# Hybrid decoder layer on eight cores: first two chunks by parts, row sums read later, three output banks, POOL work in another order

## The chip, the cores and the metric

The kernel runs on the 8 cores of one Trainium2 chip. Each core computes 128 of the 1024 output tokens. The metric is the device time of the slowest core in microseconds (us). In the rows, PE is TensorE, DVE is VectorE, ACT is ScalarE, POOL is GpSimd and SP is the engine whose queue issues nearly all DMAs.

## The reference

One layer with D = 1024 and S = 1024: `x + concat(A, B, C) @ w_out`, where all three read one projection of the normed input.

```python
h = rms_norm(x, norm_g)
proj = h @ w_in
(aq, ak, av, az, iq, ik, iw, pu, pz, gq, gk, gv, gg, gz) = split_columns(proj)
q = rms_norm(aq, att_q_gain) * 64 ** -0.5          # 6 heads x 64
k = rms_norm(ak, att_k_gain)
score = sum_h relu(iq_h . ik) * iw_h / 2           # 4 indexer heads, causal
ya = softmax over the top 256 keys by score of q.k, times v, times silu(az)
yb = pool_mixer(pu, pool_w, pool_scale) * silu(pz) # trailing windows 2, 4, 8, 16
glog = log_sigmoid(gg @ gla_w_gate + gla_b_gate) / 16
yc = rms_norm(gla_chunked(gq, gk, gv, glog), gla_out_gain) * silu(gz)
return x + concat(ya, yb, yc) @ w_out
```

## The kernel before

**Tiling.** Each core gets the 1024 tokens that end with its own 128, as 8 tiles of 128 (the last is its own), and D as K = 8 chunks of 128. fp32 products that need precision are made of two rounded parts: `hT_hi`, `hT_lo` of the input times its gain and `..._hi`, `..._lo` of each weight. `three` (line 406) issues hi x hi, hi x lo and lo x hi; each of its matmuls loads its own weights into TensorE.

**Stage A (PE lines 458 to 485).** For chunk k and tile t, bank t collects 468 columns (index key, gate input, index weight, key). ScalarE rounds x to `hT_hi` (lines 863, 868), VectorE subtracts for `hT_lo` (1083, 1091), ScalarE squares x and VectorE adds the squares into `sq_sum` (1098), and POOL splits the weights `w_a` (1326, 1327). After tile 3 of chunk 6, eight matmuls with a column of ones (line 478) put the row sums of squares into spare columns (from `SSC` = 480) of bank 7. VectorE reads them into `rtmp` (1103), and POOL raises them to -1/2 (`rstd`, 1345). ScalarE then keeps the tiles as `a_tok` (881). PE waits for `ms_ready` ahead of tile 7 of chunk 6, since that tile writes the bank that VectorE reads. After tile 3 of chunk 7 come `index_queries` (waits for the first `a_tok`) and the turning of the index keys.

**Scores and search (VectorE).** `dots` makes the indexer's products, ScalarE takes their relu, and VectorE adds four heads into `scores` (1137). A search of 31 rounds over bits then finds the 256th largest score (lines 1165 to 1178); into its rounds are woven `sum_late_keys` after round `SUM_AT` (kss 1144, ktmp 1146, then `k_summed`) and eight `norm_keys` (1157).

**Shared tiles and own chunks (PE).** 16 shared tiles `s` (8 with the weights `w_g`, 8 with `w_v`) alternate with 40 own chunks m, whose weights serve only the core's 128 tokens. Own chunks 0 to 7 use `w_aq` as it is with `hT_own` (line 498), the plain sum of the two parts for the own tile, made by POOL (1349). From m = 8 each chunk's weights go through a ring of three: SP loads `raw`, ScalarE rounds `own_hi` (901), POOL subtracts `own_lo` (1335). `own_chunk(m)` waits until POOL's counter `w_ready` says that it and everything ahead of it in POOL's order is done.

**What sets the order.** Every engine's order is written out by hand, so POOL does its list strictly in order: splits of all shared weights (the last four behind `a_made`, hT_own and `dots_added`), then in the loop over s the own_lo of that step, the gates' sums (`nl`), and at the end of step s the powers `key_norms` (1361, `rk`) that `NORMS_IN[s]` lists. `load_w(i)` on SP waits until weight i - 3 is split. SP issues `w_aq` behind the weights up to w_v chunk 4 and behind `a_made`.

**Output.** `out(first, end, half)` sums 512 columns a time into banks 2 and 3; VectorE adds x for three column ranges (`OUT_PARTS`, line 1310), of which the last two share bank 3, and SP stores each.

Of the kernel before, what the change touches and what calls it, by code (L numbers as in the profile page):

```python
# [19 lines left out]
P = 128  # L20
S = 1024
D = 1024
T = S // P
# [39 lines left out]
PIECES += [(k, 512 * half, 512 * half + 512) for k in range(1, K) for half in range(2)]  # L63
NORMS_IN = {1: (0, 1), 2: (2, 3), 3: (4, 5), 5: (6, 7)}
SUM_AT = 2
# [33 lines left out]
def program(nc, d):  # L99
    ctx = ExitStack()  # L100
    with ctx:
# [146 lines left out]
        first_x = [sem(f"first_x{n}") for n in range(FIRST)]  # L248
# [8 lines left out]
        x_squared, sq_added, ss_made, ms_ready, rstd_ready = (sem(n) for n in ("x_squared", "sq_added", "ss_made", "ms_ready", "rstd_ready"))  # L257
# [57 lines left out]
        def pieces(i):  # L315

            return FIRST // 2 * (i + 1) if i < 2 else FIRST + i - 1

        @block.sync
        def _(sp):  # L320
# [28 lines left out]
            for k in range(1, K):  # L349
                load_w(k)  # L350
                for half in range(2):
                    i = 2 * k + half
                    if i >= 8:
# [9 lines left out]
            load_to(shared_at(2, 5))  # L363
# [41 lines left out]
        def _(pe):  # L405
# [52 lines left out]
            for k in range(K):  # L458
                if k == 0:
                    pe.wait_ge(w0_split, 1)  # L460
                else:
                    pe.wait_ge(w_ready, k)
                for t in range(T):
                    if k == K - 2 and t == T - 1:
                        pe.wait_ge(ms_ready, 1)
                    if k == 0 and t % 2 == 0:
                        pe.wait_ge(hT_ready, t // 2 + 1)
                    elif t % 4 == 0:
                        pe.wait_ge(hT_ready, pieces(2 * k + t // 4))
                    last = three(bank[t][:, 0:WA], hT_hi[:, k, tiles(t)], hT_lo[:, k, tiles(t)], wa_hi[:, k, :], wa_lo[:, k, :],  # L470
                                 k == 0, k == K - 1)
                    if k == K - 1:
                        last.then_inc(a_made, 1)
                    if k == K - 2 and t == T // 2 - 1:
# [366 lines left out]
            out(0, 3, 1)  # L841
            pe.wait_ge(mix_c, 1)
            turn_mix(5, 8, 1)
            out(3, 5, 1)
            pe.wait_ge(mixT_kept, 2)
            out(5, 8, 0).then_inc(out_made, 1)
            out(5, 8, 1).then_inc(out_made, 1)

        @block.scalar
        def _(act):  # L850
# [13 lines left out]
            for i in range(2 * K):  # L864
                k, cols = i // 2, slice(512 * (i % 2), 512 * (i % 2) + 512)
                if k:
                    act.wait_ge(xT_in[i % 8], 16 if i < 10 else 32)
# [203 lines left out]
        def _(dve):  # L1071
# [13 lines left out]
            for i in range(2 * K):  # L1085
                k, half = i // 2, i % 2
                cols = slice(512 * half, 512 * half + 512)
                if k:
# [13 lines left out]
            dve.wait_ge(ss_made, 1)  # L1102
            vec.tensor_scalar(rtmp[:, :], bank[T - 1][:, SSC:SSC + T], 1.0 / D, EPS, ALU.mult, ALU.add).then_inc(ms_ready, 1)
# [203 lines left out]
            for first, end in OUT_PARTS:  # L1307
                n = first // 512
                dve.wait_ge(out_made, n + 1)
                vec.tensor_tensor(outb[:, first:end], bank[2 + n][:, first - 512 * n:end - 512 * n], x_own[:, first:end],  # L1310
# [3 lines left out]
        def _(pool):  # L1314
# [31 lines left out]
            for i in range(2 * K, 2 * K + 4):  # L1346
# [160 lines left out]
```

## Time and profile before

| | us |
|---|---|
| median of 3 runs | 220.27 (219.71 to 237.16) |
| the profiled execution | 219.73 |
| its span on the slowest core | 218.0 (cores 217.2 to 218.0) |
| PE busy | 209.3 |
| VectorE busy | 150.6 |
| POOL busy | 118.6 |
| ScalarE busy | 103.7 |
| DMA | 31.28 MB |

The span goes from the first to the last instruction; the time of an execution also holds what lies around it. Busy time says how much an engine works, and not whether anyone waits for it: a wait costs only where the waiting engine's own work sets the end. A row of the timeline gives start, duration, engine, line, operation, and in brackets how long the engine was idle before it and what released it.

### The profile page before, as it was taken

The page shows a single profiled execution, that of the slowest core. Times are in us where ns is not written, and L with a number is a line of the kernel's source. Part 1 is how long each engine was busy: PE and PEld are TensorE (multiplying, and loading weights), DVE is VectorE, ACT ScalarE, POOL GpSimd, SP SyncE. Part 2 cuts the span into 40 slices and gives each one's busy share as a digit, 9 for nine tenths or more (in the row PEclk, how much of TensorE's full clock was granted, in tenths as well). Part 3 has the DMA queues.
Part 4 walks back from the last instruction along what each step waited for, and adds up shares of the span by engine and source line. Part 5 has one row for each costly group of instructions (what it writes and reads, how often), then busy time and mean ns, then how long its engine had stood idle before and what let it go on. Part 6 is the DMA issues. An engine that isn't in the chain of part 4 may idle for free.

```text
span 218.0 us, 3771 instructions; the slowest of 8 cores (217.2 to 218.0 us)
## 1 busy us (share of the span) xinstructions
PE 209.3 (96%) x1393; PEld 178.5 (82%) x1393; DVE 150.6 (69%) x308; ACT 103.7 (48%) x196; POOL 118.6 (54%) x121
## 2 busy tenths in 40 slices
PE   7989999999999999899999999999999999999994
PEld 5878888978687989799988899898878879987541
DVE  2299999657789999999999999994237372222102
ACT  5494484343545498553638437666082505220100
POOL 0289929578808299999989648796901000000200
PEclk9999999999999999999999999999999999999999
DMA  5899797304682315341343434236799999130002
GB/s 135 204 334 276 205 293 203 81 9 102 140 260 73 80 45 145 88 128 51 99 130 114 144 103 125 63 101 120 241 171 254 327 293 350 57 93 6 0 0 96
DMA packets 16434, 31.28 MB, mean 143 GB/s; under 512 B 2336, under 2 KB 8608, under 8 KB 16160
## 3 DMA queue, kind: packets, MB, share of 16 engines
q1 hardware_dynamic: 16272, 31.04, 50.4%
q8 instruction: 11, 0.18, 0.4%
q14 instruction: 7, 0.06, 0.1%
q10 hardware_dynamic: 144, 0.00, 0.0%
HBM read 30.51 MB, written 0.52 MB: 142 GB/s over the span
## 4 chain that ended last, share of the span: by engine, by line
PE 53%; DVE 17%; POOL 16%; issue 6%; DMA 3%; ACT 2%; SPq 1%; DVEq 0%; ACTq 0%; POOLq 0%
PE ps L410 8%; PE ps L745 8%; DVE sq_sum L1098 7%; PE ps L412 7%; PE ps L411 7%; POOL own_lo L1335 7%; PE ps L819 6%; POOL rk L1361 4%; DMA x_raw<-in_xT 3%; PE ps L640 3%; PE ps L726 3%; PE ps L710 2%; DVE relus L1150 2%; POOL nl L1366 2%; POOL nl L1375 2%
## 5 line engine op out<-in xcount | busy, mean ns | idle before, releaser
L1335 POOL TENSOR_TENSOR own_lo<-raw,own_hi 128x512 fp32r<-128x512 f32 (+2 forms) x32 | 43.2, 1366 | 10.5 <-ACT own_hi L901 10.0
L1150 DVE TENSOR_SCALAR_CACHE_REDUCE relus<-scores,cand 128x1024 uint8<-128x1024 f32 x32 | 40.6, 1269 | 0.0
L901 ACT ACTIVATE own_hi<-raw 128x512 fp32r<-128x512 f32 (+2 forms) x32 | 18.7, 592 | 17.5 <-DMA raw<-in_w_own 8.9
L410 PE MATMUL ps<-wa_hi,hT_hi 128*128 128x468 f32 x64 | 24.7, 387 | 1.0 <-DVE hT_lo L1091 0.6
L411 PE MATMUL ps<-wa_lo,hT_hi 128*128 128x468 f32 x64 | 24.3, 380 | 0.0
L412 PE MATMUL ps<-wa_hi,hT_lo 128*128 128x468 f32 x64 | 24.1, 376 | 0.0
L1434 POOL TENSOR_SCALAR gtmp<-gss 128x4 f32<-128x4 f32 x1 | 0.2, 193 | 40.2 <-ACT osq L1065 40.2
L410 PE MATMUL ps<-wg_hi,hT_hi 128*128 128x288 f32 x64 | 20.6, 322 | 0.3
L410 PE MATMUL ps<-wv_hi,hT_hi 128*128 128x288 f32 x64 | 18.9, 296 | 0.5 <-PE ps L412 0.3
L411 PE MATMUL ps<-wg_lo,hT_hi 128*128 128x288 f32 x64 | 18.9, 295 | 0.0
L411 PE MATMUL ps<-wv_lo,hT_hi 128*128 128x288 f32 x64 | 18.9, 295 | 0.0
L412 PE MATMUL ps<-wv_hi,hT_lo 128*128 128x288 f32 x64 | 18.9, 295 | 0.0
L412 PE MATMUL ps<-wg_hi,hT_lo 128*128 128x288 f32 x64 | 18.9, 295 | 0.0
L1098 DVE TENSOR_TENSOR sq_sum<-sq_sum,x_sq 128x512 f32<-128x512 f32 x14 | 18.0, 1288 | 0.0
L410 PE MATMUL ps<-own_hi,hT_hi 128*128 128x512 f32 (+3 forms) x40 | 15.2, 381 | 1.1 <-POOL own_lo L1335 1.1
L410 PEld LDWEIGHTS ps<-wa_hi,hT_hi 128*128 128x128 f32 x64 | 12.3, 192 | 4.0 <-POOL wa_lo L1327 1.0
L1091 DVE SCALAR_TENSOR_TENSOR hT_lo<-x_raw,norm_g,hT_hi 128x512 fp32r<-128x512 f32 x14 | 12.9, 924 | 2.5 <-ACT hT_hi L868 2.5
L412 PE MATMUL ps<-own_hi,hT_lo 128*128 128x512 f32 (+3 forms) x40 | 14.2, 356 | 0.0
L411 PE MATMUL ps<-own_lo,hT_hi 128*128 128x512 f32 (+3 forms) x40 | 14.2, 355 | 0.0
L410 PEld LDWEIGHTS ps<-wg_hi,hT_hi 128*128 128x128 f32 x64 | 12.0, 188 | 2.5 <-issue 1.8
L412 PEld LDWEIGHTS ps<-wa_hi,hT_lo 128*128 128x128 f32 x64 | 12.2, 190 | 1.6
L410 PEld LDWEIGHTS ps<-wv_hi,hT_hi 128*128 128x128 f32 x64 | 12.0, 188 | 1.7 <-issue 1.3
(232 smaller groups left out, 523.1 us busy)
## 6 DMA issues: line engine op xcount, KB each, us to landing
raw<-in_w_own SPq DMA_DIRECT2D x16, 256.0 KB, 2.8
wo<-in_w_out SPq DMA_DIRECT2D x8, 512.0 KB, 8.6
x_raw<-in_xT SPq DMA_DIRECT2D x14, 256.0 KB, 5.6
xu_first<-in_x SPq DMA_DIRECT2D x8, 256.0 KB, 6.7
raw<-in_w_a SPq DMA_DIRECT2D x8, 234.0 KB, 5.0
raw<-in_w_own SPq DMA_DIRECT2D x8, 224.0 KB, 2.9
w_aq<-in_w_own SPq DMA_DIRECT2D x2, 768.0 KB, 8.2
raw<-in_w_gv SPq DMA_DIRECT2D x8, 192.0 KB, 2.5
```

What stands on the lines that cost most here:

```text
L410: mm(out, a_hi, b_hi, start=start, stop=False, **more)
L411: mm(out, a_hi, b_lo, start=False, stop=False, **more)
L412: return mm(out, a_lo, b_hi, start=False, stop=stop, **more)
L640: last = mm(bank[6 + hh][:, tiles(2 * i, 2)], qT[rows, p, :], kT[rows, p, tiles(4 * half + 2 * i, 2)], start=True, stop=True)
L745: last = mm(bank[2 * half + c // 2][:, (c % 2) * GKW:(c % 2 + 1) * GKW], xu[i % XRAW][:, tiles(c)], ed[:, t, :], start=(n == 0 and c % 2 = ...
L819: last = mm(bank[2 + half], turned, wo[:, k, cols], start=(k == 0), stop=(k == K - 1))
L901: run(own_hi[m % RING][:, 0:own_width(m)], raw[:, i % RAW, 0:own_width(m)], ACT.Copy).then_inc(own_rounded, 1)
L1091: vec.scalar_tensor_tensor(out=hT_lo[:, k, cols], in0=x_raw[:, i % 8, :], scalar=norm_g[:, k:k + 1], in1=hT_hi[:, k, cols].bitcast(F32), o ...
L1098: vec.tensor_tensor(sq_sum[:, cols], sq_sum[:, cols], x_sq[:, i % 2, :], ALU.add).then_inc(sq_added, 1)
L1150: link(vec.tensor_scalar(out=seen[:, 0:S], in0=scores[:, :], scalar1=threshold, scalar2=None, op0=op, op1=ALU.add, accum_out=cnt[:, :]))
L1335: gp.tensor_tensor(own_lo[m % RING][:, 0:width], raw[:, own_at(m) % RAW, 0:width], own_hi[m % RING][:, 0:width].bitcast(F32), ALU.subtract ...
L1361: gp.tensor_tensor(rk[:, cols], ktmp[:, cols], neghalf[:, cols], ALU.pow).then_inc(rk_ready, 1)
```

## The change

1. Chunk 0 and chunk 1 of stage A go by parts: for a group of tiles first all hi x hi products, then all hi x lo, then all lo x hi, each with its own wait. Groups are tiles 0-1, 2-3, 4-5, 6-7 for chunk 0, and 0-1, 2-3, 4-7 for chunk 1. The first half of x for chunk 1 arrives, is rounded and is subtracted in two pieces of 256.
2. `ms_ready` is waited for ahead of tile 7 of chunk 7, and VectorE reads the row sums when tile 7 of chunk 6 is added (`tile_added`).
3. The output's three column ranges get a bank each (2, 3, 4).
4. POOL splits the last four chunks of `w_v` before it waits for `a_made`, hT_own and the scores; SP loads them ahead of `w_aq`.
5. `SUM_AT` is 1, and `NORMS_IN` puts six of the eight powers at step 1 and two at step 2.

```diff
-PIECES += [(k, 512 * half, 512 * half + 512) for k in range(1, K) for half in range(2)]
-NORMS_IN = {1: (0, 1), 2: (2, 3), 3: (4, 5), 5: (6, 7)}
-SUM_AT = 2
+PIECES += [(1, 0, 256), (1, 256, 512), (1, 512, 1024)] + [(k, 512 * half, 512 * half + 512) for k in range(2, K) for half in range(2)]
+NORMS_IN = {1: (0, 1, 2, 3, 4, 5), 2: (6, 7)}
+SUM_AT = 1
...
-            load_to(shared_at(2, 5))
+            load_to(shared_at(2, K - 1) + 1)
...
+            def by_parts(k, first, end):
+                group = [(bank[t][:, 0:WA], hT_hi[:, k, tiles(t)], hT_lo[:, k, tiles(t)]) for t in range(first, end)]
+                if k == 0:
+                    pe.wait_ge(w0_rounded, 1)
+                    pe.wait_ge(hi_ready, first // 2 + 1)
+                else:
+                    pe.wait_ge(w_ready, k)
+                    pe.wait_ge(hi_ready, FIRST + first // 2 + 1 if first < 4 else pieces(3))
+                for out, h_hi, _ in group:
+                    mm(out, h_hi, wa_hi[:, k, :], start=(k == 0), stop=False)
                 if k == 0:
                     pe.wait_ge(w0_split, 1)
-                else:
-                    pe.wait_ge(w_ready, k)
+                for out, h_hi, _ in group:
+                    mm(out, h_hi, wa_lo[:, k, :], start=False, stop=False)
+                pe.wait_ge(hT_ready, first // 2 + 1 if k == 0 else (FIRST + first // 2 + 1 if first < 4 else pieces(3)))
+                for out, _, h_lo in group:
+                    mm(out, h_lo, wa_hi[:, k, :], start=False, stop=False)
...
+            for k in range(2, K):
+                pe.wait_ge(w_ready, k)
                 for t in range(T):
-                    if k == K - 2 and t == T - 1:
+                    if k == K - 1 and t == T - 1:
                         pe.wait_ge(ms_ready, 1)
...
+                    if k == K - 2 and t == T - 1:
+                        last.then_inc(tile_added, 1)
...
-            def out(first, end, half):
-                cols = slice(512 * half, 512 * half + 512)
+            def out(first, end, part):
+                cols = slice(*OUT_PARTS[part])
...
-                    last = mm(bank[2 + half], turned, wo[:, k, cols], start=(k == 0), stop=(k == K - 1))
+                    last = mm(bank[2 + part][:, 0:cols.stop - cols.start], turned, wo[:, k, cols], start=(k == 0), stop=(k == K - 1))
...
             out(0, 3, 1)
+            out(0, 3, 2)
...
             out(5, 8, 1).then_inc(out_made, 1)
+            out(5, 8, 2).then_inc(out_made, 1)
...
             dve.wait_ge(ss_made, 1)
+            dve.wait_ge(tile_added, 1)
...
-            for i in range(2 * K, 2 * K + 4):
+            for i in range(2 * K, 3 * K):
                 split(i)
             pool.wait_ge(a_made, T)
...
-            pool.wait_ge(dots_added, IH)
-            for i in range(2 * K + 4, 3 * K):
-                split(i)
```

**POOL, from the middle of the w_v splits to the fourth own_lo.** `wv_hi`, `wv_lo` are the halves of one split, `rk` the powers for the key norms, `own_lo` 128x448 the own chunks from 8 on. Before:

```order
L1349 TENSOR_TENSOR hT_own<-hT_hi,hT_lo 128x1024 [waits a_made]
L1326 TENSOR_SCALAR wv_hi<-raw 128x288 [waits w_in2,dots_added]
L1327 TENSOR_TENSOR wv_lo<-raw,wv_hi 128x288 [waits pool_done]
...
L1355 TENSOR_TENSOR qgain<-qgain,kgain 128x64 [waits const_in]
L1361 TENSOR_TENSOR rk<-ktmp,neghalf 128x6 [waits k_summed] x2
L1335 TENSOR_TENSOR own_lo<-raw,own_hi 128x448 [waits own_rounded]
L1361 TENSOR_TENSOR rk<-ktmp,neghalf 128x6 [waits k_summed] x2
L1335 TENSOR_TENSOR own_lo<-raw,own_hi 128x448 [waits own_rounded]
L1375 TENSOR_TENSOR nl<-nl,sp_r 128x768 [waits sp_kept]
```

Now:

```order
L1367 TENSOR_SCALAR wv_hi<-raw 128x288 [waits w_in2]
L1368 TENSOR_TENSOR wv_lo<-raw,wv_hi 128x288 [waits pool_done]
L1390 TENSOR_TENSOR hT_own<-hT_hi,hT_lo 128x1024 [waits a_made]
L1393 TENSOR_TENSOR qgain<-qgain,kgain 128x64 [waits const_in]
L1399 TENSOR_TENSOR rk<-ktmp,neghalf 128x6 [waits k_summed] x6
L1376 TENSOR_TENSOR own_lo<-raw,own_hi 128x448 [waits own_rounded]
L1399 TENSOR_TENSOR rk<-ktmp,neghalf 128x6 [waits k_summed] x2
L1376 TENSOR_TENSOR own_lo<-raw,own_hi 128x448 [waits own_rounded]
L1413 TENSOR_TENSOR nl<-nl,sp_r 128x768 [waits sp_kept]
```

All splits now stand ahead of hT_own, none waits for `dots_added`, and six powers stand ahead of the first own_lo where two stood.

**PE at its start.** Before, by tile:

```order
L410 MATMUL ps<-wa_hi,hT_hi 128x468 [waits hT_ready,w0_split]
L411 MATMUL ps<-wa_lo,hT_hi 128x468
L412 MATMUL ps<-wa_hi,hT_lo 128x468
L410 MATMUL ps<-wa_hi,hT_hi 128x468
L411 MATMUL ps<-wa_lo,hT_hi 128x468
```

Now, by parts of two tiles:

```order
L474 MATMUL ps<-wa_hi,hT_hi 128x468 [waits hi_ready,w0_rounded]
L474 MATMUL ps<-wa_hi,hT_hi 128x468
L478 MATMUL ps<-wa_lo,hT_hi 128x468 [waits w0_split]
L478 MATMUL ps<-wa_lo,hT_hi 128x468
L481 MATMUL ps<-wa_hi,hT_lo 128x468 [waits hT_ready]
```

The first matmul no longer waits for the split of the weights or for hT_lo; they are waited for two and four matmuls later.

## Rows read from the trace of the kernel before

**Rows 1.** The page, sections 1 and 2: busy us (share) xinstructions, and granted clock.

```profile
PE 209.3 (96%) x1393; PEld 178.5 (82%) x1393; DVE 150.6 (69%) x308; ACT 103.7 (48%) x196; POOL 118.6 (54%) x121
...
PEclk9999999999999999999999999999999999999999
```

**Rows 2.** Waits of PE: engine and line, releaser, total us, times, longest.

```profile
PE ps L410 <- POOL own_lo L1335: 1.1, 2, 0.9
```

**Rows 3.** Timeline, PE, chunks 0, 1: start, duration, operation, [idle before, releaser].

```profile
5.70 0.73 PE L410 MATMUL ps<-wa_hi,hT_hi 128*128 128x468 f32 x1
...
12.18 0.46 PE L410 MATMUL ps<-wa_hi,hT_hi 128*128 128x468 f32 x1 [0.58 <-DVE hT_lo L1091]
```

**Rows 4.** Timeline, 38 to 48 us, around the row sums.

```profile
38.89 1.29 DVE L1098 TENSOR_TENSOR sq_sum<-sq_sum,x_sq 128x512 f32<-128x512 f32 x1
...
40.32 1.86 PE L478 MATMUL ps<-ones,sq_sum 128*128 128x1 f32 x16
...
44.44 0.16 DVE L1103 TENSOR_SCALAR rtmp<-ps 128x8 f32<-128x8 f32 x1
...
44.66 0.48 PE L410 MATMUL ps<-wa_hi,hT_hi 128*128 128x468 f32 x1 [0.46 <-DVE rtmp L1103]
...
44.75 1.66 POOL L1345 TENSOR_TENSOR rstd<-rtmp,neghalf 128x8 f32<-128x8 f32 x1 [3.41 <-DVE rtmp L1103]
...
46.44 2.35 ACT L881 ACTIVATE a_tok<-ps,rstd 128x468 f32<-128x468 f32 x4 [4.24 <-POOL rstd L1345]
...
47.94 0.28 PE L410 MATMUL ps<-wiq_hi,hT_hi 128*128 128x256 f32 x1
```

**Rows 5.** Timeline, 55 to 66 us, around hT_own.

```profile
55.73 0.43 POOL L1326 TENSOR_SCALAR wv_hi<-raw 128x288 fp32r<-128x288 f32 x1
56.25 0.80 POOL L1327 TENSOR_TENSOR wv_lo<-raw,wv_hi 128x288 fp32r<-128x288 f32 x1
57.00 2.35 POOL L1349 TENSOR_TENSOR hT_own<-hT_hi,hT_lo 128x1024 f32<-128x1024 f32 x1
...
59.47 1.28 DVE L1137 SCALAR_TENSOR_TENSOR scores<-relus,iw,valid 128x1024 f32<-128x1024 f32 x1
...
62.96 2.68 DVE L1137 SCALAR_TENSOR_TENSOR scores<-relus_late,iw,scores 128x1024 f32<-128x1024 f32 x2 [0.82 <-ACT relus_late L907]
...
65.69 2.10 PE L498 MATMUL ps<-w_aq,hT_own 128*128 128x384 f32 x6
```

**Rows 6.** Tile w_aq: its two transfers of 768 KB, issued at 54.96.

```profile
DMA to landing us min/median/max: 7.2/8.2/9.2
```

**Rows 7.** Timeline, VectorE, an operation with two inputs while POOL makes own_lo.

```profile
139.42 1.85 DVE L1192 SCALAR_TENSOR_TENSOR relus<-relus,need 128x1024 f32<-128x1024 f32 x1
```

**Rows 8.** Timeline, 69 to 85 us, VectorE's search and POOL's powers.

```profile
69.39 1.27 DVE L1150 TENSOR_SCALAR_CACHE_REDUCE relus<-scores,cand 128x1024 uint8<-128x1024 f32 x1
...
72.96 1.75 DVE L1144 TENSOR_REDUCE kss<-ksq_late 128x24 f32<-128x1536 f32 x1
...
75.02 2.63 POOL L1361 TENSOR_TENSOR rk<-ktmp,neghalf 128x6 f32<-128x6 f32 x2 [3.85 <-DVE ktmp L1146]
77.62 1.15 POOL L1335 TENSOR_TENSOR own_lo<-raw,own_hi 128x448 fp32r<-128x448 f32 x1
...
82.41 1.85 POOL L1375 TENSOR_TENSOR nl<-nl,sp_r 128x768 f32<-128x768 f32 x1
```

**Rows 9.** Timeline, PE, first matmuls of own chunks 8, 10 and 11.

```profile
81.02 0.37 PE L410 MATMUL ps<-own_hi,hT_hi 128*128 128x448 f32 x1
...
86.18 0.37 PE L410 MATMUL ps<-own_hi,hT_hi 128*128 128x448 f32 x1
...
89.84 0.47 PE L410 MATMUL ps<-own_hi,hT_hi 128*128 128x448 f32 x1 [0.91 <-POOL own_lo L1335]
```

**Rows 10.** Timeline, the output's last matmuls (PE) and last additions (VectorE).

```profile
207.90 7.03 PE L819 MATMUL ps<-wo,mixT 128*128 128x512 f32 x16
...
214.97 0.76 DVE L1310 TENSOR_TENSOR outb<-ps,x_own 128x256 f32<-128x256 f32 x2 [1.81 <-PE ps L819]
```

More of the change, by code:

```diff
@@ L247, in program @@
         xT_in = [sem(f"xT_in{i}") for i in range(8)]
-        first_x = [sem(f"first_x{n}") for n in range(FIRST)]
+        first_x = [sem(f"first_x{n}") for n in range(FIRST + 2)]
         w0_rounded, w0_split = sem("w0_rounded"), sem("w0_split")
@@ L256, in program @@
         hi_ready, hT_ready, w_ready, own_rounded = (sem(n) for n in ("hi_ready", "hT_ready", "w_ready", "own_rounded"))
-        x_squared, sq_added, ss_made, ms_ready, rstd_ready = (sem(n) for n in ("x_squared", "sq_added", "ss_made", "ms_ready", "rstd_ready"))
+        x_squared, sq_added, ss_made, tile_added, ms_ready, rstd_ready = (
+            sem(n) for n in ("x_squared", "sq_added", "ss_made", "tile_added", "ms_ready", "rstd_ready"))
         a_made, a_kept, b_made, b_kept, iq_made, iq_kept = (
@@ L315, in pieces @@
         def pieces(i):
-            return FIRST // 2 * (i + 1) if i < 2 else FIRST + i - 1
+            return 2 * i + 2 if i < 3 else i + 4
         @block.sync
@@ L352, in _ @@
                     i = 2 * k + half
+                    if i == 2:
+                        for n in (FIRST, FIRST + 1):
+                            _, first, end = PIECES[n]
+                            sp.dma_start(x_raw[:, i, first:end], d["xT"][P:2 * P, first:end]).then_inc(first_x[n], 16)
+                        continue
                     if i >= 8:
@@ L844, in _ @@
             out(3, 5, 1)
+            out(3, 5, 2)
             pe.wait_ge(mixT_kept, 2)
@@ L865, in _ @@
                 k, cols = i // 2, slice(512 * (i % 2), 512 * (i % 2) + 512)
-                if k:
-                    act.wait_ge(xT_in[i % 8], 16 if i < 10 else 32)
+                if i == 2:
+                    for n in (FIRST, FIRST + 1):
+                        _, first, end = PIECES[n]
+                        act.wait_ge(first_x[n], 16)
+                        run(hT_hi[:, 1, first:end], x_raw[:, 2, first:end], ACT.Copy, scale=norm_g[:, 1:2]).then_inc(hi_ready, 1)
+                elif k:
+                    act.wait_ge(xT_in[i % 8], 16 if i < 10 or i == 10 else 32)
                     run(hT_hi[:, k, cols], x_raw[:, i % 8, :], ACT.Copy, scale=norm_g[:, k:k + 1]).then_inc(hi_ready, 1)
@@ L1087, in _ @@
                 cols = slice(512 * half, 512 * half + 512)
-                if k:
+                if i == 2:
+                    for n in (FIRST, FIRST + 1):
+                        _, first, end = PIECES[n]
+                        dve.wait_ge(hi_ready, n + 1)
+                        vec.scalar_tensor_tensor(out=hT_lo[:, 1, first:end], in0=x_raw[:, 2, first:end], scalar=norm_g[:, 1:2],
+                                                 in1=hT_hi[:, 1, first:end].bitcast(F32), op0=ALU.mult, op1=ALU.subtract).then_inc(hT_ready, 1)
+                elif k:
                     dve.wait_ge(hi_ready, pieces(i))
@@ L1306, in _ @@
             dve.wait_ge(res_in, 16)
[L1307 to L1310, printed above, removed]
+            for part, (first, end) in enumerate(OUT_PARTS):
+                dve.wait_ge(out_made, part + 1)
+                vec.tensor_tensor(outb[:, first:end], bank[2 + part][:, 0:end - first], x_own[:, first:end],
                                   ALU.add).then_inc(out_added, 1)
```

12 lines of the change are left out of this document (7 added, 5 removed).

## The prediction

> **What bounds the kernel now.** I read the head of the page first: TensorE (PE) is busy for 209.3 of 218.0 us [rows 1], so only something that moves PE's own timeline moves the end. The table of waits comes next: what PE waits for longest after its start is GpSimd's (POOL's) second halves of the own weights, own_lo, 1.1 us in two waits, the longer 0.9 [rows 2]. Then the timeline, place by place. PE's other visible stops ahead of 100 us are 0.58 ahead of the second chunk [rows 3] and 0.46 for the mean squares [rows 4]. So the whole sum of what can be won is near 2.5 us, about 1%, and what has to be watched is work that the change puts into POOL's queue ahead of something that PE reads.
>
> **The start (k = 0 and 1 by parts, smaller pieces).** The same 48 matmuls and weight loads are issued, in another order, so no TensorE work is added. The first can start when the warm-up is out, about 0.5 us ahead of 5.70, and most of the 0.58 at 12.18 goes [rows 3]. Added are one DMA issue on SP's queue (0.4 us, so everything behind it is issued 0.4 later), one small ScalarE and one small VectorE operation. I cost these at nothing or at most 0.3 us on the sum chain below, because VectorE and POOL run in step there. PE would reach the row sums (k = 6, after tile 3) 1.0 us early, at 39.3. But the row sums need the last sq_sum, and VectorE ends that at 38.89 + 1.29 = 40.18; PE starts them at 40.32 today [rows 4]. VectorE's chain of 14 pairs keeps its length, so **of 1.0 us some 0.1 is kept**: the next late thing is the sum of squares.
>
> **Row sums read later.** The wait of 0.46 (with the restart 0.6) at 44.66 goes. The new order is: row sums 1.7, four tiles of 3 matmuls (44.66 to 47.94 is 5 tiles, so 0.64 a tile: 2.55), the end of the last (modelled, 0.2 more), then rtmp 0.16, rstd on POOL 1.66, first a_tok on ScalarE 2.35/4 = 0.59 [rows 4]. That is 40.25 + 1.7 + 2.55 + 0.2 + 2.4 + hand-offs 0.2 = 47.3; PE has four more tiles meanwhile and is there at 47.1. It waits 0.2 in a new place and starts the index queries at 47.3 instead of 47.94. **Gain so far 0.6.** Bounds: 0.2 (sum chain 0.3 late and hand-offs doubled) and 1.0 (nothing late).
>
> **The last four w_v splits moved up.** They take about 0.43 + 0.80 each when alone (the two halves of one at 55.73 and 56.25 [rows 5]). Before, POOL does hT_own at 57.00 for 2.35, then rests until the scores are done, and hT_own is ready 6 us before PE wants it at 65.69 [rows 5]. Now four splits stand ahead of it, and so do three DMAs on SP ahead of w_aq. Alone they would take 57.3 to 62.5 and hT_own would end near 64.9: no cost. They aren't alone. From 59 to 65.7 VectorE adds the four heads to the scores, each operation with two inputs of 1024. While POOL works, such an operation takes 1.85 instead of 1.28 [rows 5, 7], and POOL is held the same way. I step it through: splits 21 to 23 have six POOL operations, scores four VectorE ones, taking turns from 58.9, with a pause of VectorE for PE's later dots (62.4). The scores end at about 65.5 (65.67 before: the gain of 0.6 is used up); the last split ends at 66.7, hT_own at 69.1. PE wants it at 65.1 and gets it at 69.1: **PE is 3.4 us later than today's 65.69.** The Trainium skill ("SBUF — State Buffer", Who interferes with whom) says that a VectorE instruction with two SBUF inputs and a GpSimd one that reads SBUF block each other, whoever starts first holding the shared ports for the whole instruction. [rows 7] agrees in kind: 0.57 is added to 1.28. Taken at its full word, each scores operation would stand behind a whole POOL operation of 0.80 rather than 0.57, four times 0.23 more: hT_own at 70.0 and the sum at 222.5, where the row's figure gives 221.6. w_aq is issued when split 20 is done, near 59 instead of 54.96; it lands 7.2 to 9.2 us after [rows 6], its first half at about 66.3, inside hT_own's wait.
>
> **Key norm powers moved up, sums one round earlier.** The late key sums are read after round 1 of the search, 1.8 us earlier (two rounds lie between 69.39 and 72.96 [rows 8]); so the powers rk can start at 75.02 - 1.8 = 73.2, or 0.2 to 0.7 later with the scores. But in front of own_lo(8) there are now six of them, not two: 6 x 1.31 = 7.9, and own_lo 1.15, so it is ready at 82.1 to 82.8 instead of 78.8. Two more powers (2.6) and own_lo(9): 85.9 to 86.5. Then nl 1.85 and own_lo(10): 89.1 to 89.7 [rows 8]. PE uses 8 at 81.02 and 10 at 86.18, a step of 2.58 a chunk, and 11 at 89.84 after its wait of 0.91 [rows 9]. If PE came on time it would wait 1.3, then 1.2, then 0.5, and reach 11 at 92.2 to 92.5. Coming 3.4 late from hT_own, it reaches 8 at 84.4, finds everything ready, and reaches 11 at 89.84 + 3.4 - 0.9 = 92.3. **Both roads lead to the same place: 2.5 us later at own chunk 11.** That makes the figure firmer than either step; they aren't added. Behind it POOL has four powers fewer and PE is later, so the second wait for own_lo (1.1 - 0.9 = 0.2 [rows 2]) goes. The split of w_v itself buys nothing behind the scores: POOL idles 3.85 us today before the powers [rows 8].
>
> **Output in three banks.** 512 columns take 7.03/16 = 0.43 per pass, 384 take 2.10/6 = 0.33 [rows 5, 10]: time goes with columns, so two of 256 cost what one of 512 does (bound: 0.3 more for eight extra weight loads, on the path). The last 256 columns are added when PE ends, the 256 before them while it still works: one of two additions leaves the end, 0.76/2 = 0.4 [rows 10]. **Gain 0.4.**
>
> **Sum** against the profiled execution (219.73 us, span 218.0): 219.73 + 3.4 - 0.9 - 0.2 - 0.4 = 221.6; the start's 0.6 is inside the 3.4. The runs have the median 220.27 and the lowest 219.71, so the profiled one is like the lowest. Within this case the price of the crowd at hT_own (0 if splits finish ahead of the scores, up to 5) is floored by the powers' queue, hence 220.4 to 222.9.
>
> **Rivals.**
> - *The gains survive.* POOL gets through splits between VectorE's pauses and ktmp comes so early (by 71.5) that own_lo(8) is ready at 80.5. Then 0.6 at the start, 0.9 + 0.2 of own_lo waits and 0.4 at the end are won: 217.6. Against it: round 1 ends where the scores end plus 5.4, and six powers are 7.9 whatever else happens. For it: PE has almost no slack anywhere else, and the start's stops are real.
> - *It evens out.* The scores keep their start, the power queue costs 1.3 at own chunk 8, and ring refills catch up because SP has loaded further ahead: 219.7, plus or minus 0.5.
> - *Slower than I forecast.* hT_own slips to 70.5 (POOL loses every turn), a stop of PE over 4 us, and its granted clock, full (2.4 GHz) in every slice [rows 1], falls. The first matmul after the start took 0.73 against 0.46 later [rows 3]; if PE runs the next 4 us at the lower of its levels, 1.2 GHz, it loses 2. Then 219.73 + (70.5 - 65.69) - 0.9 - 0.2 - 0.4 + 2 = 225.0. It decides where hT_own comes after 70 and the clock drops in PE's stop; no stop here is as long. The Trainium skill ("TensorE: Matmul & The Clock Gate", What's actually happening) says that an idle TensorE is throttled to half and warms up again when busy; nothing in this trace shows it after the start.
>
> **Chances.** Forecast 0.55 (221.6), gains survive 0.2 (217.6), evens out 0.12, slower 0.13 (225.0). The range 217.5 to 223.6 holds the first three but for their edges and leaves out most of the last. A measurement of this kernel tells 2% (4.4 us) from no change: faster by more 0.02, within 0.91, slower by more 0.07 (above 224.7).
>
> **What would show it.** Right: PE's waits show 3 to 4 us in all for hT_own, w_aq and own_lo, where today it is 1.1; POOL busy through 57 to 69; scores of 1.8 to 1.9; six rk in a row near 73; the first PE wait for hT_lo and that for rtmp gone, a short one for a_tok or sq_sum in their place; one VectorE addition after PE's end. Wrong: hT_own ended before 66 together with own_lo(8) before 81; then the faster rival holds. A lower PEclk digit near 66 means the slower one.

## The result, and the profile after

The changed kernel takes **225.09 us** (median of 4 runs, 224.66 to 225.92) against 220.17 for the kernel before in the same batch of runs: ratio 1.0235, 95% interval 1.0194 to 1.0277. It is slower, and 3.5 us above the forecast of 221.6, outside the range.

From the page of the changed kernel, the span, TensorE's line and two of the lines in 40 slices (a digit is tenths of a slice; PEclk is the granted clock):

```profile
span 223.2 us, 3811 instructions; the slowest of 8 cores (218.9 to 223.2 us)
...
PE 213.2 (96%) x1409; PEld 183.9 (82%) x1409; DVE 148.0 (66%) x309; ACT 103.8 (47%) x197; POOL 120.6 (54%) x121
...
PE   7999999999977999999999999999999999999995
...
PEclk9999999999995599999999999999999999999999
```

Two digits of PEclk are 5, where [rows 1] shows 9 throughout. TensorE is busy for 3.9 us more, with 16 more matmuls and no other work added: it is busy longer because it is slower. In front of the two slices PE stops. The table of waits of core 0 (waiting, releaser, total us, times, longest):

```profile
PE ps L525 <- POOL hT_own L1390: 3.0, 1, 3.0
PE ps L424 <- DVE nl L1112: 1.3, 1, 1.3
```

No own_lo stands there, where [rows 2] had 1.1 us. POOL on that core (start, duration, line, operation):

```profile
59.87 1.35 POOL L1367 TENSOR_SCALAR wv_hi<-raw 128x288 fp32r<-128x288 f32 x1
61.30 1.68 POOL L1368 TENSOR_TENSOR wv_lo<-raw,wv_hi 128x288 fp32r<-128x288 f32 x1
...
66.06 2.35 POOL L1390 TENSOR_TENSOR hT_own<-hT_hi,hT_lo 128x1024 f32<-128x1024 f32 x1
...
73.01 7.79 POOL L1399 TENSOR_TENSOR rk<-ktmp,neghalf 128x6 f32<-128x6 f32 x6 [4.32 <-DVE ktmp L1188]
84.84 1.16 POOL L1376 TENSOR_TENSOR own_lo<-raw,own_hi 128x448 fp32r<-128x448 f32 x1 [4.04 <-ACT own_hi L936]
```

The last two splits (rounding and subtraction) take 1.35 and 1.68 beside the scores, against about 0.43 and 0.80 alone [rows 5]; hT_own ends at 68.41, where before it was ready over 6 us ahead of PE. The granted clock of each core in this profile:

```profile
core 0: 223.2 us, clock 0.977
core 1: 222.4 us, clock 0.985
core 2: 218.9 us, clock 1.000
core 3: 219.0 us, clock 1.000
core 4: 221.7 us, clock 0.985
core 5: 221.0 us, clock 0.992
core 6: 220.4 us, clock 0.992
core 7: 219.0 us, clock 1.000
```

The span goes with the clock. Core 0 and core 2 leave the stop together, and PE's next groups read (core 0 first, then core 2):

```profile
68.47 4.21 PE L525 MATMUL ps<-w_aq,hT_own 128*128 128x384 f32 x6 [2.97 <-POOL hT_own L1390]
72.61 1.66 PE L568 MATMUL ps<-wg,ggT 17*128 17x192 f32 x16
```

```profile
68.40 2.20 PE L525 MATMUL ps<-w_aq,hT_own 128*128 128x384 f32 x6 [3.67 <-POOL hT_own L1390]
70.53 0.93 PE L568 MATMUL ps<-wg,ggT 17*128 17x192 f32 x16
...
91.56 0.37 PE L416 MATMUL ps<-own_hi,hT_hi 128*128 128x448 f32 x1
```

The same six matmuls take 4.21 us on core 0 and 2.20 on core 2. The table by stretches of core 0 (us, PE busy, granted clock, DMA share, GB/s):

```profile
61.00:65.00 4.00, 4.00 (x43) 1.00 0.99 232
65.00:68.40 3.40, 0.50 (x4) 0.87 0.96 305
68.40:72.00 3.60, 3.53 (x6) 0.50 0.28 98
72.00:76.00 4.00, 4.00 (x25) 0.50 0.00 0
76.00:80.00 4.00, 4.00 (x20) 0.78 0.00 0
80.00:84.00 4.00, 4.00 (x28) 1.00 0.00 0
```

0.50 is 1.2 GHz. Own chunk 8 starts at 88.29 on core 0 and at 83.82 on core 2: with nearly the same end of the stop (68.47 and 68.40), the clock alone costs core 0 4.4 us. Over four runs, 32 core executions, the mean span is 218.91 at full clock (11 of them), 220.28 at 0.992 (9), 222.18 at 0.985 (5) and 223.26 at 0.977 (7). In the next batch of runs 88 core executions of the kernel before were all at 0.997 or more, mean 217.62. The time of a run is its slowest core's span plus about 1.7, so one core that loses the clock is enough.

In some executions, of the kernel before as well, one die (cores 0 to 3 or 4 to 7) or both ran at a lower clock for nearly the whole span (so its 237.16), and what follows counts only the other runs and, core by core, only the other dies.

### The profile page after: what moved, and what is told of

The parts are those of the page before. It is cut to its first block, busy times and chain, and to the rows that moved or that the text cites. A ratio compares the mean times of both kernels' runs of the same rounds, so it can differ in the third digit from the quotient of the medians.

```text
span 223.2 us, 3811 instructions; the slowest of 8 cores (218.9 to 223.2 us)
## 1 busy us (share of the span) xinstructions
PE 213.2 (96%) x1409; PEld 183.9 (82%) x1409; DVE 148.0 (66%) x309; ACT 103.8 (47%) x197; POOL 120.6 (54%) x121
## 4 chain that ended last, share of the span: by engine, by line
PE 78%; POOL 9%; DVE 4%; DMA 4%; issue 2%; SPq 1%; ACT 0%; DVEq 0%; POOLq 0%
PE ps L416 15%; PE ps L417 14%; PE ps L418 14%; PE ps L772 7%; PE ps L846 6%; PE ps L525 4%; POOL wv_lo L1368 3%; PE ps L667 3%; DMA x_raw<-in_xT 3%; PE ps L753 3%; PE ps L737 2%; POOL wv_hi L1367 2%; PE ps L837 1%; DMA raw<-in_w_v 1%; PE ps L580 1%
## 5 line engine op out<-in xcount | busy, mean ns | idle before, releaser
L1376 POOL TENSOR_TENSOR own_lo<-raw,own_hi 128x512 fp32r<-128x512 f32 (+2 forms) x32 | 42.0, 1322 | 18.8 <-ACT own_hi L936 18.7
L416 PE MATMUL ps<-wg_hi,hT_hi 128*128 128x288 f32 x64 | 21.4, 334 | 0.3
L416 PE MATMUL ps<-wa_hi,hT_hi 128*128 128x468 f32 x48 | 18.3, 381 | 0.6 <-DVE hT_lo L1132 0.6
L417 PE MATMUL ps<-wa_lo,hT_hi 128*128 128x468 f32 x48 | 18.1, 377 | 0.0
L418 PE MATMUL ps<-wa_hi,hT_lo 128*128 128x468 f32 x48 | 17.9, 374 | 0.0
L1139 DVE TENSOR_TENSOR sq_sum<-sq_sum,x_sq 128x512 f32<-128x512 f32 x14 | 14.9, 1064 | 0.0
L416 PEld LDWEIGHTS ps<-wg_hi,hT_hi 128*128 128x128 f32 x64 | 12.5, 195 | 2.9 <-issue 2.5
L1270 DVE CUSTOM_DVE_ANT_0 prob<-ps,valid 128x512 f32<-128x512 f32 x8 | 5.2, 689 | 13.6 <-PE ps L667 13.6
L1132 DVE SCALAR_TENSOR_TENSOR hT_lo<-x_raw,norm_g,hT_hi 128x512 fp32r<-128x512 f32 x13 | 13.8, 1059 | 0.0
L417 PEld LDWEIGHTS ps<-wg_lo,hT_hi 128*128 128x128 f32 x64 | 12.5, 195 | 0.7 <-issue 0.3
```

What stands on the lines that cost most here:

```text
L416: mm(out, a_hi, b_hi, start=start, stop=False, **more)
L417: mm(out, a_hi, b_lo, start=False, stop=False, **more)
L418: return mm(out, a_lo, b_hi, start=False, stop=stop, **more)
L1132: vec.scalar_tensor_tensor(out=hT_lo[:, k, cols], in0=x_raw[:, i % 8, :], scalar=norm_g[:, k:k + 1], in1=hT_hi[:, k, cols].bitcast(F32), o ...
L1139: vec.tensor_tensor(sq_sum[:, cols], sq_sum[:, cols], x_sq[:, i % 2, :], ALU.add).then_inc(sq_added, 1)
L1376: gp.tensor_tensor(own_lo[m % RING][:, 0:width], raw[:, own_at(m) % RAW, 0:width], own_hi[m % RING][:, 0:width].bitcast(F32), ALU.subtract ...
```

## The experiments

**Theory:** the late hT_own stops PE, and the clock that falls behind the stop makes most of the loss. **Rivals:** POOL's powers make it; or the clock is a symptom, and the late copy costs the same without it. The table gives for each kernel how many of its core executions were under full clock (wherever the clock fell), and the mean span of those at full clock, with that of the kernel before in the same batch (for the changed kernel: in the next batch). The kernel before differs by up to 0.35 between batches, so kernels of different batches are best compared by their differences to it.

| kernel | median us | under full clock | mean span at full clock (before) |
|---|---|---|---|
| changed | 225.09 | 21 of 32 | 218.91 (217.62) |
| splits_back | 221.51 | 5 of 32 | 218.44 (217.62) |
| powers_back | 227.08 | 28 of 32 | 219.95 (217.62) |
| both_back | 219.83 | 7 of 80 | 216.76 (217.62) |
| kept_warm | 222.76 | 7 of 32 | 219.13 (217.62) |
| own_copy_first | 222.35 | 7 of 56 | 218.67 (217.97) |
| start_only | 220.04 | 5 of 80 | 217.51 (217.97) |
| late_sums_only | 220.77 | 0 of 80 | 218.36 (217.97) |
| three_and_no_wait | 220.1 | 3 of 96 | 217.45 (217.97) |
| sums_read_early | 220.40 (one run) | 4 of 36 | 216.93 (217.68) |
| shorter_stop | 226.66 (one run) | 10 of 20 | 219.18 (217.68) |
| seven_ahead | 224.12 | 14 of 28 | 219.96 (217.73) |
| warm_and_seventh | 221.76 (one run) | 0 of 36 | 219.55 (217.73) |
| sums_at_seventh | 218.78 (one run) | 0 of 36 | 216.64 (217.68) |
| tuned_again / tuned_repeat | 218.47 / 218.79 | 0 of 76 | 216.27 / 216.61 (217.68 / 217.73) |
| tuned_third | 217.98, 218.91 | 0 of 36 | 215.68 (217.73) |

### Which edit costs

**splits_back**: the last four splits and SP's loads as before.

```diff
-            for i in range(2 * K, 3 * K):
+            for i in range(2 * K, 2 * K + 4):
                 split(i)
             pool.wait_ge(a_made, T)
...
+            pool.wait_ge(dots_added, IH)
+            for i in range(2 * K + 4, 3 * K):
+                split(i)
```

> The changed kernel with the last four w_v splits and their loads put back behind the scores; powers, start, row sums and output as changed. My theory (late hT_own is what stops PE, and the stop lets the granted clock fall): PE no longer stops ahead of own chunk 0, the clock stays 1.00 on every core. What is left is the queue of six powers ahead of own_lo(8): PE waits about 1.5 us at own chunk 8, 1.2 at 9, 0.5 at 10 and reaches 11 near 91.4: 220.7 us (220.2 to 221.5). Rival (the powers cost nothing): 217.6. Rival (the clock falls for another reason, such as the start by parts): some cores still under 1.00 and 222 to 225.

Measured 221.51, ratio 1.007 (1.0051 to 1.0089), 3.6 us less than the changed kernel. The stop at hT_own is gone, and waits for own_lo are there instead:

```profile
PE ps L416 <- POOL own_lo L1376: 2.2, 3, 1.0
```

Six powers (7.79 us) stand ahead of own_lo(8). Their price at full clock is the difference to both_back: 218.44 - 216.76 = 1.7.

**powers_back**: NORMS_IN and SUM_AT of the kernel before, the splits early.

> The changed kernel with SUM_AT = 2 and the powers where they were; w_v splits still ahead of hT_own. My theory: the stop of 3 to 4 us ahead of own chunk 0 stays as it is, since hT_own does not depend on the powers, and with it the fall of the clock on some cores: 225 us (223.5 to 226), like the changed kernel. Rival (the powers are the cause of the loss): 220 or less.

227.08, ratio 1.0313: 2 us worse than the changed kernel, where no difference was expected. PE waits 0.5 to 0.8 for own_lo again, and 28 of 32 core executions lose the clock, not 21. Why more of them do stays open: the stops, 2.62 to 3.30, are no longer than in the changed kernel.

**both_back**: both undone; start, later row sums and three banks stay.

> The changed kernel with w_v splits and powers both as before: only the start by parts, the late row sums and the output in three banks are left. My theory: no stop, clock 1.00, gain 0.3 to 0.6 at the start and 0.4 at the end, and the old wait of 0.9 at own chunk 11 grows by what PE has gained, since POOL there is bound by the scores and not by PE: 219.3 (218.8 to 219.7). If POOL follows PE there, 218.7. Rival (the start's 1.0 us is kept in full): 218.2.

219.83, ratio 0.9992 (0.9962 to 1.0021). At full clock it gains 0.86 us a core, near the 1.0 that the forecast's small terms (0.6 and 0.4) give together, but 7 of 80 core executions lose clock, and the slowest of eight gives the gain back. So **without the two moves of POOL work no loss is left**. At full clock they cost 1.7 (powers alone), 3.2 (splits alone, from only four core executions) and 2.15 together: their costs don't add up, as the forecast said.

### Is it the clock, or the stop

**kept_warm**: 24 discarded matmuls while PE waits for hT_own.

```diff
                 if b == AQ:
+                    if m == 0:
+                        for _ in range(24):
+                            mm(bank[2][:, 0:WB], hT_hi[:, 0, tiles(0)], wg_hi[:, 0, :], start=True, stop=True)
                     pe.wait_ge(h_own_ready, 1)
```

> The changed kernel with 24 matmuls of 288 columns, whose result is thrown away, put into PE's stop ahead of own chunk 0 (3.2 us of work, into a bank that the chunk clears after). It prices the clock alone: hT_own still ends near 68.4. My theory (stop 3 us plus a fallen clock of up to 4.4 us on the worst core): all cores at 1.00, every core's span near the 218.9 to 219.0 of the cores that kept the clock: 220.7 us (220.3 to 221.5). Rival (cores are slow for another reason than the idle PE): 224 to 225.

222.76, ratio 1.0117: 2.3 us less than the changed kernel, from matmuls that compute nothing. PE on core 0, with the stretch behind:

```profile
64.92 3.32 PE L524 MATMUL ps<-wg_hi,hT_hi 128*128 128x288 f32 x24
68.10 2.20 PE L528 MATMUL ps<-w_aq,hT_own 128*128 128x384 f32 x6
```

```profile
65.00:68.40 3.40, 3.40 (x26) 1.00 0.93 273
68.40:72.00 3.60, 3.60 (x28) 1.00 0.08 29
```

The copy comes just as late, the clock stays, the six matmuls take 2.20. The mean at full clock (219.13) is near that of the changed kernel (218.91): what changed is the clock. It stayed 2 us above what was expected. About 1 us of that is a second place where a clock falls, at 40 to 48 us (below: 221.76 without it); most of the rest is that the expectation took the mean core for the slowest.

**own_copy_first**: hT_own ahead of the last four splits, which still run beside the scores.

> The changed kernel with POOL's own copy hT_own put ahead of the last four w_v splits (which still don't wait for the scores), loads issued at SP in their old place. hT_own then ends at about 57, as in splits_back, and the splits run beside the scores as in the changed kernel, so this takes the stop at hT_own away and leaves the contention. Theory (stop and clock fall are the whole loss): PE does not wait at hT_own, the clock keeps 1.00 on 27 or so of 32 core executions, and as the scores are 1 us later than in splits_back the powers and own_lo(8) are later by about 0.5: mean span at 1.00 of 218.9, median 221.9 (221.2 to 222.6). Rival (the four splits between count and powers in the old place cost more than their contention): under splits_back's 221.51, at 220.5.

222.35; at full clock 218.67. hT_own ends at 59.2, no core stops at it, and at full clock it is only 0.24 us better than the changed kernel (0.6 by the differences to the kernel before), because the waits for own_lo (2.2) come instead. The stop's time was indeed not added to the powers'; what it did add was the clock.

**shorter_stop** (only the last subtraction behind hT_own) and **seven_ahead** (one whole split behind it) were to shorten the stop.

> The changed kernel, but the last of the eight w_v pairs is divided: its rounding stays ahead of hT_own, its subtraction comes behind. hT_own then starts and ends some 1.6 us earlier (one subtraction measured 0.8 to 1.67 there), so PE's stop at it, 2.65 to 3.71 us in the changed kernel, becomes 1.0 to 2.1 us. It tells whether a shorter stop keeps the clock. Theory A (it is the length of the stop that loses the clock, up to some length nothing is lost): no core falls at hT_own, mean span at 1.00 unchanged near 218.9 (the stop was spent against the own_lo wait later), median 222.2 (221.6 to 222.9), as kept_warm's 222.76. Theory B (any stop there risks it, the length does not matter): 10 or more of 32 core executions lose clock at 65 to 80 us, and the median is 224 to 225.

> The changed kernel with seven of the last eight w_v splits ahead of hT_own and the eighth behind it. hT_own starts 2.1 to 3.1 us earlier (a pair measured 1.9 to 3.1 beside the scores) but now itself runs beside the scores, where it measured 3.2 in shorter_stop: it ends at 65.6 to 67, and PE's stop is 0.3 to 1.6 us. Theory A (short stops keep the clock): none of the core executions falls at 65 to 80 us, some 5 of 32 dip at the row sums, mean span at 1.00 218.9, median 222.0 (221.4 to 222.6). Theory B (any stop there risks it): 10 or more of 32 fall, 224.

Both shortened the stop less than expected on most cores, since hT_own now runs beside the scores itself and takes 3.2 to 3.35 there, not 2.35: PE waits 2.2 to 2.9 on five cores of shorter_stop's profile and 0.9 on three, 2.4 on five of seven_ahead's and 0.9 on one. Half of the core executions lost clock. In the profile of seven_ahead cores 3 and 4 stop alike (core 3 first, the stretch behind it, then core 4):

```profile
67.93 3.65 PE L525 MATMUL ps<-w_aq,hT_own 128*128 128x384 f32 x6 [2.45 <-POOL hT_own L1390]
```

```profile
68.00:72.00 4.00, 4.00 (x18) 0.64 0.48 138
```

```profile
67.71 2.20 PE L525 MATMUL ps<-w_aq,hT_own 128*128 128x384 f32 x6 [2.45 <-POOL hT_own L1390]
```

```profile
68.00:72.00 4.00, 4.00 (x31) 1.00 0.37 115
```

Equal stops of 2.45, and one core loses the clock where the other keeps it. In the changed kernel the cores that lost it had stopped for 2.65 to 3.71, those that kept it for 2.81 to 3.67. The short stops tell more. None of the four cores that waited 0.89 to 0.93 for hT_own lost the clock there, but these cores then waited 1.94 or 1.95 for own_lo(8), and behind that wait three of the four lost it. Core 1 of seven_ahead, the wait and the stretches around it:

```profile
86.01 0.47 PE L416 MATMUL ps<-own_hi,hT_hi 128*128 128x448 f32 x1 [1.94 <-POOL own_lo L1376]
```

```profile
84.00:88.00 4.00, 2.06 (x11) 0.88 0.22 55
88.00:92.00 4.00, 4.00 (x22) 0.69 0.37 99
```

In the profiles of splits_back and own_copy_first PE waited up to 1.0 for own_lo on all eight cores, in the kernel before 1.2 or 1.3 for hT_lo at chunk 1 on three, and none fell there. So the runs favour B with a bound: stops of 1.9 us and more risk the clock, on some cores. Where between 1.3 and 1.9 the risk begins, and what makes one core fall and another not, stays open.

### The second place where a clock falls

In both_back and start_only some cores fall with no stop at hT_own at all; of the changed kernel's profile core 4 falls here too, besides its fall behind hT_own. **start_only** is the start by parts and the later row sums alone, **late_sums_only** the later row sums in the kernel before.

> The changed kernel's start by parts with smaller x pieces, and its later row sums; output, w_v splits, powers and the count's step as in the kernel before. Theory A (the clock dips at 40 to 48 us come with the start by parts): about a tenth of the core executions under 1.00, at 1.00 a mean span of 217.1 (both_back's 216.76 and 0.4 for the output), median 220.2 (219.3 to 221). If the output in three banks were the cause of the dips, none would show here and the median would be 219.0.

> The kernel before with the row sums' result read later (after the last tile of the second last chunk is added, PE's wait for it a chunk later), and nothing else. It tells where the clock dips at 40 to 48 us come from. Theory A (the start by parts brings PE to the row sums 0.5 to 1.1 us ahead of the last sq_sum, and the wait and the 1-column products together lose the clock): no dip here, all 32 core executions at 1.00, mean span 217.1 (the 0.5 us at the index queries), median 219.7 (219.3 to 220.1). Theory B (the dip is the later reading's): 3 to 8 of 32 core executions under 1.00, median 220 to 221.

start_only 220.04 (ratio 0.9981, 0.9957 to 1.0005), 5 of 80 under full clock; late_sums_only 220.77 (1.0009, 0.9991 to 1.0027), 0 of 80. Core 4 of start_only, the row sums, the index queries and the stretches between:

```profile
40.24 1.95 PE L505 MATMUL ps<-ones,sq_sum 128*128 128x1 f32 x16 [0.43 <-DVE sq_sum L1136]
...
49.23 0.39 PE L416 MATMUL ps<-wiq_hi,hT_hi 128*128 128x256 f32 x1 [0.30 <-ACT a_tok L913]
```

```profile
40.00:44.00 4.00, 3.76 (x22) 0.79 0.29 74
44.00:48.00 4.00, 4.00 (x17) 0.78 0.02 6
```

A wait of 0.43 for the last sq_sum and then 1.7 us of one-column products come ahead of the fall; the stretch to the index queries takes 8.99 instead of 7.33. In the ten profiles that have the start by parts with the products after the fourth tile, 18 cores at full clock waited 0.37 to 1.24 for sq_sum and 10 of them fell; of the 60 others none fell there.

**sums_at_seventh** is both_back with the products moved behind the seventh tile. Their result is read only behind the eighth anyway.

```diff
-                    if k == K - 2 and t == T // 2 - 1:
+                    if k == K - 2 and t == T - 2:
```

> both_back (start by parts, row sums read later, three banks, nothing else) with the row sums' eight products after the seventh tile of the second last chunk, not after the fourth; their result is read only after the eighth tile anyway. PE comes to them 1.9 us later, when sq_sum is ready on every core. Theory A (the clock dips at 40 to 48 us come from PE's wait of 0.4 to 0.6 us for sq_sum followed by the 1-column products): the wait is gone, no core execution under 1.00 (both_back: 7 of 80), mean span 216.7, the median falls from both_back's 219.83 to 219.2 (218.7 to 219.6). Theory B (the 1-column products alone do it, or the start's other waits): as many dips as before, 219.8.

0 of 36 under full clock, mean 216.64, its one run 218.78 beside 219.69 to 220.08 of the kernel before. Over all kernels: with the start by parts and the sums after the fourth tile, 16 of 196 core executions fell (both_back, start_only, sums_read_early); after the seventh tile none of 184; with the start of the kernel before 10 of 636. The products stay as they were and PE's wait ahead of them is gone, so the wait belongs to most of the falls. It isn't needed for every one. Core 6 of sums_at_seventh's profile ran at 0.81 from 12 us on, and came to the products without a wait; they and the stretches around them:

```profile
44.69 2.18 PE L505 MATMUL ps<-ones,sq_sum 128*128 128x1 f32 x16
```

```profile
44.00:46.00 2.00, 2.00 (x15) 0.81 0.00 0
46.00:48.00 2.00, 2.00 (x10) 0.62 0.03 8
48.00:50.00 2.00, 2.00 (x7) 0.50 0.02 4
```

There the clock fell from 0.81 to 0.50 behind the one-column products alone.

**warm_and_seventh** takes both places from the changed kernel.

> The changed kernel with kept_warm's 24 discarded products ahead of hT_own and the row sums' products after the seventh tile (as in sums_at_seventh). Both stops in which a core's clock was seen to fall are filled or gone. Theory (the clock is the whole of what the forecast missed): every core execution at 1.00, mean span 219.1 as kept_warm's cores at 1.00, the worst of eight 0.7 above, median 221.4 (220.9 to 221.8), the 221.6 that the sum gave. Rival (the worst of eight comes from starts and transfers that differ by core, not from the clock): 222.5, no better than kept_warm's 222.76.

Every core execution at 1.00, and its one run took 221.76. **That is within 0.2 of the 221.6 that was forecast: the clock is what the sum lacked.** The nearness is in part luck: its cores at full clock are 1.8 above the kernel before, those of the changed kernel 1.3, where the sum had 1.9.

### The small terms

**sums_read_early**: both_back with the row sums read as before. **three_and_no_wait**: three banks and SUM_AT = 1 on the kernel before.

> both_back with the row sums read as in the kernel before (no wait for the eighth tile at DVE, PE's wait a chunk earlier): start by parts and three banks alone. In the traces so far the stretch from row sums to index queries is 7.33 us on every core where they are read late (0.31 of it a wait for a_tok), and 6.87 on five of eight cores where they are read early (7.1 to 7.6 on the others, that wait for rtmp). Theory A (the later reading costs more than it gives): with PE 0.5 us earlier the early reading gives 6.87 to 7.6 by core, so the mean span falls by 0.2 to 216.5, the median 219.6 (219 to 220.2). Theory B (with the start by parts PE comes to the wait for rtmp too early on most cores): 7.6 on most, mean span 217.0, median 220.1.

> The kernel before with two edits alone: the output in three banks, and the count's last step given out one earlier (SUM_AT = 1), nothing at the start, no splits or powers moved. Theory (the chip as the first four runs showed it): the only cost of SUM_AT in the changed kernel was bound up with the rest; here it takes away the own_lo wait of 1.1 us at chunk 11 only in part, since the powers keep their place: 0.5 of it. The output gives 0.4. No start by parts, so no core's clock dips at 40 to 48 us: all cores at 1.00, mean span 217.62 - 0.9 = 216.7, worst of eight near it, median 219.3 (218.8 to 219.7). Rival (SUM_AT does nothing here, the chain from the count to own_lo(8) is bound by the powers): 219.8.

SUM_AT gave nothing: the wait for own_lo at chunk 11 is 0.9 as before. So the output is worth 217.97 - 217.45 = 0.5; by both_back (0.86 over before) and start_only (0.46) it is 0.4. The later row sums are worth what their surroundings make of them. Core 3 of late_sums_only, then core 3 of the kernel before:

```profile
41.18 1.84 PE L481 MATMUL ps<-ones,sq_sum 128*128 128x1 f32 x16
...
48.51 0.39 PE L411 MATMUL ps<-wiq_hi,hT_hi 128*128 128x256 f32 x1 [0.30 <-ACT a_tok L884]
```

```profile
40.70 1.84 PE L478 MATMUL ps<-ones,sq_sum 128*128 128x1 f32 x16
...
47.57 0.28 PE L410 MATMUL ps<-wiq_hi,hT_hi 128*128 128x256 f32 x1
```

7.33 us against 6.87. Five of the eight cores before run the stretch unbroken in 6.87; [rows 4] is core 4, with 7.62, the longest of the eight. Alone the later reading costs 0.4 (218.36 against 217.97). With the start by parts the early reading is longer than 6.87 on five of six cores (7.1 to 8.6, the longest with a fallen clock), and there the later one gains 0.1, by the gains over before of both_back (0.86) and sums_read_early (0.75).

### A version that beats both

**tuned_again** adds to sums_at_seventh two edits, **tuned_third** one more.

```diff
-                    if k == K - 1 and t == T // 2 - 1:
+                    if k == K - 1 and t == T // 2:
                         index_queries()
                         turn_index_keys(0, 4)
-                    if k == K - 1 and t == T - 3:
+                    if k == K - 1 and t == T - 2:
                         turn_index_queries()
...
-NORMS_IN = {1: (0, 1), 2: (2, 3), 3: (4, 5), 5: (6, 7)}
+NORMS_IN = {1: (0, 1), 2: (2, 3), 4: (4, 5), 5: (6, 7)}
...
-                if s == 7:
+                if s == 10:
                     pool.wait_ge(dots_added, 1)
                     gp.tensor_scalar(valid[:, :], valid[:, :], NEGM, 1.0, ALU.add, ALU.mult).then_inc(valid_moved, 1)
```

> sums_at_seventh with two more edits: the index queries (and the turning of keys and queries behind them) one tile later in the last chunk, so that PE doesn't wait 0.31 us for a_tok and its matmuls start unbroken; and the key norm powers (4, 5) one own step later (NORMS_IN 4 in place of 3), so that own_lo(11) does not stand behind 2.62 us of powers and PE's wait of 0.9 us (with the restart 1.07) at chunk 11 goes. If both waits are on the path: 0.4 and 1.0 less than sums_at_seventh, mean span 215.3, median 217.8 (217.2 to 218.6), faster than the kernel before by 1%. Rival: what hangs on the powers (the scaled keys) or on the dots comes later and PE waits there as long: 219.2.

> tuned_again with one more edit: POOL's 1.25 us on valid stands three own steps later (step 10 for step 7), where POOL waits for ScalarE anyway and its result is wanted only at 142.8 us. In tuned_again the wait of 0.9 us at chunk 11 was gone, but one of 0.96 (with the restart 1.1) for own_lo came at 109.7 us, behind that instruction. If the wait goes for good: mean span 215.2, median 217.4 (217.1 to 217.9). Rival (the wait moves once more, to the next late own_lo or to DVE's mask): 218.4.

tuned_again lost the wait at chunk 11 and found one of 1.0 for a later own_lo behind POOL's `valid`: the rival. Repeated as tuned_repeat it took 218.79, ratio **0.994 (0.9921 to 0.9959)**. With `valid` three steps later that wait is gone too; the waits of core 0 of tuned_third:

```profile
PE ps L424 <- DVE nl L1112: 1.3, 1, 1.3
PE ps L474 <- POOL wa_lo L1368: 0.6, 1, 0.6
PE ps L737 <- DVE probT L1293: 0.5, 1, 0.5
```

Its mean span is 2.05 below the kernel before's, its two runs 217.98 and 218.91 against 220.01 to 220.46. In a repeat (tuned_third_repeat) the cores at full clock had a mean of 215.62 against 217.76; sums_at_seventh had 216.77 in the same batch (seventh_repeat). About 1% better than the kernel before, from two runs and the spans by core.

## Why the prediction was wrong

- **The clock, the step that failed.** The sum 219.73 + 3.4 - 0.9 - 0.2 - 0.4 has no term for it. "Slower than I forecast" put it at a chance of 0.13, tied it to a stop over 4 us with hT_own after 70, and priced it at 2 us. It came with hT_own ending at 68.1 to 69.6 and stops of 2.65 to 3.71: five of the profile's eight cores fell behind that stop, and 21 of 32 core executions were under full clock. It cost core 0 4.4 us, since the clock stayed low for some 9 us and not 4. The argument "no stop here is as long" read the absence of a long stop as safety. Behind the start the longest stops before were 0.91 us on the core that was read and 1.33 on another, all at full clock; nothing there told what a longer one does. The Trainium skill ("TensorE: Matmul & The Clock Gate", What's actually happening) says that the chip's watching isn't tied to the kernel, so that the same program changes clock at other points from run to run; the equal stops of 2.45 with unequal outcome agree. No run here shows what decided it on a core.
- **Eight cores.** The whole sum was made for one core. The time is the slowest core's, and what happened to 21 of 32 core executions is nearly sure to happen to one of eight. The mean of all 32 spans is 220.8, which with the 1.7 would be 222.5; the slowest cores made it 225.09.
- **The late hT_own: right.** Forecast end 69.1, measured 68.41 on core 0; PE resumes at 68.16 to 69.62, on the mean of eight cores 3.3 later than before (68.7 against 65.4), where 3.4 was forecast, and 3.0 later on the three cores at full clock. The mechanism was the one named, but the split of the cost was not: four scores were to take 1.85 each, and on core 0 only the first took 1.80, while POOL paid 0.9 on each of the four operations of its last two splits (0.43 to 1.35, 0.80 to 1.68). The Trainium skill ("SBUF — State Buffer", Who interferes with whom) has one side wait while the other holds the shared ports. Waiting out a whole scores operation would be 1.28 more: POOL's 0.88 lies between that and the 0.57 that I took.
- **"Both roads lead to the same place": right.** Own chunk 11 starts at 91.56 on core 2 (92.3 forecast); on the three cores at full clock it is 2.1 later than the mean of before's eight, where 2.5 was forecast. splits_back gives the powers' road (waits of 2.2), and own_copy_first, with no stop at hT_own, is at full clock only 0.2 to 0.6 better than the changed kernel. The wait for own_lo that was to go went.
- **The start: right in kind.** PE comes early and finds sq_sum unfinished, as said; that this wait can also cost the clock was not seen.
- **The row sums: wrong in size.** The 0.6 came from core 4, whose 7.62 was the longest of eight; the reading alone costs 0.4 and pays 0.1 together with the start.
- **The output: right.** 0.4 forecast, 0.4 to 0.5 measured.

That the rest of the sum comes out near is shown by warm_and_seventh (221.76), a single run, in which the row sums' 0.6 that didn't come and other misses of some tenths offset each other.

## What to carry to other kernels

Price a new stop of TensorE not only by its length but by what the clock may do behind it: here stops of 1.9 to 3.7 us were followed by a lower clock on about half of the cores or more, at up to 4.4 us each, and filling the stop with discarded matmuls gave 2.3 us back. On several cores the slowest one sets the time, so look at every core of the trace: a wait read from the slowest core may not be there on the others, and a rare event on one core is a common one for the whole. Before a late item is moved on an in-order queue, ask whether anything has asked for it: the w_v splits were wanted by nobody, and what was behind them (hT_own) by everybody.

## What was unexpected of the hardware

- Equal stops, unequal clocks: 2.45 us on two cores of one run, 0.64 of full clock in the 4 us behind it on one, 1.00 on the other.
- A stop of 1.94 or 1.95 us was followed by a lower clock on three cores of four; one of 0.89 to 0.93 on none of four.
- A wait of 0.43 us followed by 1.95 us of one-column products was followed by a clock of 0.79 and 0.78 in the stretches from 40 to 44 and 44 to 48 us. On a core at 0.81 such products without a wait ahead were followed by 0.62 and 0.50.
- POOL's 128x1024 addition (hT_own) took 2.35 alone and 3.2 to 3.3 beside VectorE's scores, its 128x288 rounding 0.43 and 1.35 to 1.40, while on core 0 of the changed kernel the scores went from 1.28 to 1.80 at most.
